# An embedding gate's products taken in three split parts from the input before its root, with the root applied as the bank is emptied

**Trace summary.** The page is one execution under the profiler, slowest core; times in us unless marked ns, Lnnn a source line. Parts: engine busy times, 40 slices in busy tenths (PEclk is TensorE's granted clock), DMA queues, the critical chain, the costliest instruction groups (busy, mean ns, idle before and its releaser), DMA issues.

```text
span 2016.6 us, 31044 instructions
## 1 busy us (share of the span) xinstructions
PE 1890.2 (94%) x12786; PEld 1669.8 (83%) x12786; DVE 1331.1 (66%) x1779; ACT 1082.7 (54%) x1601; POOL 10.4 (1%) x12
## 2 busy tenths in 40 slices
PE   7998899999999998999899899997999979899996
PEld 5887677777777768999788799986999868799995
DVE  3625999999999986555434466543678694366542
ACT  3334888988888875343334443433544462344432
POOL 0000000000000000000000000000000020000000
PEclk9998999999999999999999899998999978899998
DMA  6325899999999993553143355423597211454410
GB/s 248 126 91 201 326 368 357 366 365 357 362 360 367 361 374 128 188 188 137 63 135 128 156 195 188 176 86 125 203 106 261 101 44 64 165 209 179 173 74 21
DMA packets 56482, 409.40 MB, mean 203 GB/s; under 512 B 15360, under 2 KB 20992, under 8 KB 22160
## 3 DMA queue, kind: packets, MB, share of 16 engines
q1 hardware_dynamic: 51792, 400.51, 55.1%
q10 hardware_dynamic: 4544, 6.85, 1.1%
HBM read 406.22 MB, written 1.11 MB: 202 GB/s over the span
## 4 chain that ended last, share of the span: by engine, by line
PE 70%; DVE 25%; ACT 3%; issue 1%; DMA 0%; ACTq 0%; DVEq 0%; SPq 0%
PE wk L1566 25%; DVE ws_moe L1050 16%; PE acc L1544 13%; PE wk L359 8%; PE wk L1004 3%; PE wk L1825 3%; PE wk L365 2%; PE wk L928 2%; PE acc L894 2%; PE acc L711 1%; DVE rstd L286 1%; PE wk L314 1%; PE acc L1854 1%; DVE sq L1117 1%; DVE xp_moe L1072 1%
## 5 line engine op out<-in xcount | busy, mean ns | idle before, releaser
L1050 DVE TENSOR_TENSOR ws_moe<-ring,ws_moe 128x1024 fp32r<-128x1024 f32 x384 | 447.4, 1214 | 5.4 <-ACT ws_moe L1043 5.2
L1043 ACT ACTIVATE ws_moe<-ring 128x1024 fp32r<-128x1024 f32 x384 | 384.3, 1051 | 5.5 <-PE wk L1004 2.2
L1566 PE MATMUL wk<-hx,gu 128*128 128x256 f32 x2112 | 277.0, 289 | 4.8 <-DVE hx L1582 4.5
L1566 PEld LDWEIGHTS wk<-hx,gu 128*128 128x128 f32 x2112 | 265.7, 195 | 10.0 <-DVE hx L1582 6.7
L1004 PE MATMUL wk<-ws_moe,xp_moe 128*128 128x512 f32 x1024 | 268.1, 404 | 1.6 <-DVE xp_moe L1072 1.6
L1544 PE MATMUL acc<-hh_ffn,dn_ffn 128*128 128x256 f32 x2112 | 267.1, 283 | 0.0
L1566 PE MATMUL wk<-hx,gu_ffn 128*128 128x256 f32 x2112 | 260.6, 283 | 0.0
L1544 PEld LDWEIGHTS acc<-hh_ffn,dn_ffn 128*128 128x128 f32 x2112 | 259.5, 192 | 0.0
L1566 PEld LDWEIGHTS wk<-hx,gu_ffn 128*128 128x128 f32 x2112 | 256.6, 192 | 0.0
L1518 ACT ACTIVATE hT<-hT 128x256 f32<-128x256 f32 x88 | 36.8, 419 | 364.0 <-DVE hT L1599 364.0
L1004 PEld LDWEIGHTS wk<-ws_moe,xp_moe 128*128 128x128 f32 x1024 | 187.1, 188 | 43.4 <-issue 2.8
(11 more groups left out here) (341 smaller groups left out, 2217.9 us busy)
## 6 DMA issues: line engine op xcount, KB each, us to landing
ring<-in_u_moe SPq DMA_DIRECT2D x129, 1536.0 KB, 8.5
ring<-in_u_ffn SPq DMA_DIRECT2D x88, 1536.0 KB, 6.6
ring<-in_u_qkv SPq DMA_DIRECT2D x12, 1024.0 KB, 4.9
ring<-in_u_ple SPq DMA_DIRECT2D x8, 1280.0 KB, 5.5
ring<-in_u_in SPq DMA_DIRECT2D x9, 1024.0 KB, 4.9
ring<-in_u_glu SPq DMA_DIRECT2D x8, 1024.0 KB, 4.9
ring<-in_u_out SPq DMA_DIRECT2D x4, 1024.0 KB, 4.8
ring<-in_u_o SPq DMA_DIRECT2D x4, 1024.0 KB, 4.8
```

The source lines that it names most:

```text
L1043: e.activation(WS[:, n % NWS, 0, :], piece(x), ACT.Copy).then_inc(s.m_hi, 1)
L1050: e.tensor_tensor(WS[:, n % NWS, 1, :], piece(x), WS[:, n % NWS, 0, :].bitcast(F32), SUB).then_inc(s.m_lo, 1)
L1566: m = e.matmul(b[:, a * T:(a + 1) * T], gu_of(c, f)[:, x, a * 1024 + k * 128:a * 1024 + (k + 1) * 128], HX[:, y, k, :], start=k == 0 and a ...
```

**Timings so far.**

| | before |
|---|---|
| median of 3 runs | 2018.98 us (2018.93 to 2019.34) |
| the profiled execution | 2018.36 us, span 2016.6 us, mean granted TensorE clock 0.968 |
| TensorE matmuls busy | 1890.2 us, 94% |
| VectorE busy | 1331.1 us, 66% |
| ScalarE busy | 1082.7 us, 54% |
| L1657, L359: projections and float32 products of the last gate | 1955.51 to 1964.35, 1970.76 to 2000.11 us of the span |
| L1474, L1484: split of a 128 x 2048 weight tile, in the feed-forward | ScalarE copy 1902 ns, VectorE subtraction 2292 ns |

**Computes.**

```python
def rmsnorm_2(x, g):
    xf = x.astype(jnp.float32)
    y = xf * lax.rsqrt(jnp.mean(xf * xf, axis=-1, keepdims=True) + RMS_EPS)
    return (y * g.astype(jnp.float32)).astype(x.dtype)

    for i in range(DEPTH_2):
        ...
        x = x + FFN_RESIDUAL * rmsnorm_2(swiglu(rmsnorm_2(x, g[4]), ffn_w_in[i, 1], ffn_w_out[i, 1]), g[5])
        gate = jax.nn.sigmoid(rmsnorm_2(x, g[6]) @ ple_w_gate[i])
        x = x + rmsnorm_2(gate * (p[i] @ ple_w_proj[i]), g[7])
```

**Change tried.** The gate's products are made as the feed-forward's are. ScalarE writes the high part of `xT` times the norm's gain into `HX`, pair by pair, beside the squares; VectorE writes the low part. Each of the four weight tiles is split: the first and third into `GU0`, the second and fourth into `pw`, a new tile of the gate's area; the first already at the end of the feed-forward. TensorE makes 48 products a bank, and the sums of squares are set between the first bank's products. VectorE empties the bank by a multiplication with the inverse root into `sg`; the sigmoid is then taken in place. In the first gate the early split of the next feed-forward's tile is moved ahead of the fourth sigmoid and the fourth gated product. Names of signals that nothing used go as well.

```diff
@@ ffn_act(e, c), after the loop over f
+            if c % 2:
+
+                e.wait_ge(s.filled, K("u", c, NF - 2) + 1)
+                ple_split_hi(e, c // 2, 0)
@@ ffn_dve(e, c), after the loop over f
+            if c % 2:
+                ple_split_lo(e, c // 2, 0)
             add_dve(e, ("ffn_out", c), 0.5)
...
+        def ple_w(i, c):
+            return ple_tiles[i][2] if c % 2 else GU0
+
+        def ple_split_hi(e, i, c):
+            arrived(e, ("ple", i, c))
+            if c >= 2:
+                e.wait_ge(s.filled, K("g", i, c - 2) + 1)
+            e.activation(ple_w(i, c)[:, 0, :], tile(("ple", i, c))[:, 0:2048], ACT.Copy).then_inc(s.w_hi, 1)
+
+        def ple_split_lo(e, i, c):
+            e.wait_ge(s.w_hi, w_parts(("ple", i)) + c + 1)
+            e.tensor_tensor(ple_w(i, c)[:, 1, :], tile(("ple", i, c))[:, 0:2048], ple_w(i, c)[:, 0, :].bitcast(F32), SUB).then_inc(s.w_lo, 1)
+
         def ple_act(e, i):
             leave(e)
-            squares_act(e, ("ple", i), ("ffn", 2 * i + 1))
+            g = ng(i, 6)
+            for j in range(4):
+                x_pair(e, ("ffn", 2 * i + 1), j)
+                for k in range(2 * j, 2 * j + 2):
+                    e.activation(HX[:, 0, k, :], xT[:, k, :], ACT.Copy, scale=g[:, k:k + 1]).then_inc(s.x_hi, 1)
+                e.activation(sq[:, 2 * j:2 * j + 2, :], xT[:, 2 * j:2 * j + 2, :], ACT.Square).then_inc(s.sqk, 1)
+            enter(e, fence_of["ple", i])
+            ple_split_hi(e, i, 1)
             root(e, ("ple", i))
-            pTt, sg = ple_tiles[i]
-            enter(e, fence_of["ple", i])
+            sg = ple_tiles[i][1]
             for c in range(4):
-                k = K("g", i, c)
-                b = bank_out(e, k)
-                e.activation(sg[:, 2 * c:2 * c + 2, :], pair(b), ACT.Sigmoid).then_inc(freed[k % 4], 1)
-            if i == 0:
-                ffn_early_act(e, 2)
+                if c < 2:
+                    ple_split_hi(e, i, c + 2)
+                bank_read(e, K("g", i, c))
+                y = sg[:, 2 * c:2 * c + 2, :]
+                e.activation(y, y, ACT.Sigmoid).then_inc(s.ple_s, 1)
+                if c == 2 and i == 0:
+                    e.wait_ge(s.filled, K("g", 0, 2) + 1)
+                    ffn_early_act(e, 2)
             add_act(e, ("ple_out", i), sg, ng(i, 7), lambda j: e.wait_ge(s.ple_y, 4 * i + j + 1))
 
         def ple_pe(e, i):
...
-            sums_pe(e, ("ple", i))
+            bsq = bank_in(e, K("norm", ("ple", i)))
             for c in range(4):
-                feature_major(e, K("g", i, c), by_k(tile(("ple", i, c))[:, 0:2048]), hT,
-                              new=(lambda t: h_tile(e, ("ple", i), t)) if c == 0 else None)
+                b = bank_in(e, K("g", i, c))
+                e.wait_ge(s.w_lo, w_parts(("ple", i)) + c + 1)
+                W = ple_w(i, c)
+                for k in range(8):
+                    if c == 0 and k % 2 == 0:
+                        e.wait_ge(s.sqk, 4 * sq_at(("ple", i)) + k // 2 + 1)
+                        for j in range(k, k + 2):
+                            m = e.matmul(bsq[:, 0:T], cs("onesD"), sq[:, j, :], start=j == 0, stop=j == 7)
+                        if k == 6:
+                            m.then_inc(s.filled, 1)
+                    if c == 0:
+                        e.wait_ge(s.x_lo, x_parts(("ple", i)) + k + 1)
+                    for a in range(2):
+                        for n, (x, y) in enumerate(THREE):
+                            m = e.matmul(b[:, a * T:(a + 1) * T], W[:, x, k * 256 + a * 128:k * 256 + a * 128 + 128], HX[:, y, k, :],
+                                         start=k == 0 and a == 0 and n == 0, stop=k == 7 and n == 2, skip_group_check=True)
+                m.then_inc(s.filled, 1)
             sums_pe(e, ("ple_out", i))
 
         def ple_dve(e, i):
             leave(e)
-            pTt, sg = ple_tiles[i]
-            scaled(e, ("ple", i), hT, xT, ng(i, 6))
+            sg = ple_tiles[i][1]
+            g = ng(i, 6)
+            for k in range(8):
+                e.wait_ge(s.x_hi, x_parts(("ple", i)) + k + 1)
+                e.scalar_tensor_tensor(out=HX[:, 1, k, :], in0=xT[:, k, :], scalar=g[:, k:k + 1], in1=HX[:, 0, k, :].bitcast(F32),
+                                       op0=MUL, op1=SUB).then_inc(s.x_lo, 1)
+            enter(e, fence_of["ple", i])
+            ple_split_lo(e, i, 1)
+            row, = inverse(e, ("ple", i))
+
+            def gated(c):
+                e.wait_ge(s.ple_s, 4 * i + c + 1)
+                y = sg[:, 2 * c:2 * c + 2, :]
+                e.tensor_tensor(y, y, acc3[:, 2 * c:2 * c + 2, :], MUL).then_inc(s.ple_y, 1)
+
             for c in range(4):
-                y = sg[:, 2 * c:2 * c + 2, :]
-                bank_read(e, K("g", i, c))
-                e.tensor_tensor(y, y, acc3[:, 2 * c:2 * c + 2, :], MUL).then_inc(s.ple_y, 1)
-                if c == 2 and i == 0:
-                    ffn_early_dve(e, 2)
+                k = K("g", i, c)
+                b = bank_out(e, k)
+                e.tensor_tensor(sg[:, 2 * c:2 * c + 2, :], pair(b), bc(row, 2), MUL).then_inc(freed[k % 4], 1)
+                if c < 2:
+                    ple_split_lo(e, i, c + 2)
+                if c in (1, 2):
+                    gated(c - 1)
+                if c == 2:
+                    gated(2)
+                    if i == 0:
+                        ffn_early_dve(e, 2)
+            gated(3)
             add_dve(e, ("ple_out", i))
```

More of the change, by code:

```diff
@@ L80, in __call__, with __init__, then @@
         return self.place[name if len(name) > 1 else name[0]]
+class Tally:
+    def __init__(self):
+        self.base, self.n = {}, 0
+    def then(self, name, n):
+        self.base[name], self.n = self.n, self.n + n
+    def __call__(self, name):
+        return self.base[name]
 class Scr:
@@ L107 @@
     "E gl_in gl cum expN glc expE mixed vz S P nrm qz gm "
-    "logits wrg xg rc gex gexd e2 e2d M flag late h2 sel m_hi m_lo m_used m_gl m_fold m_sil m_act m_tr m_mh m_mhl "
+    "wrg xg rc gex gexd e2 e2d M flag sel m_hi m_lo m_used m_gl m_fold m_sil m_act m_tr m_mh m_mhl "
     "m_last m_yl m_y m_gat m_xh m_xl m_gt m_G m_comb m_shift "
     "f_gh f_gl f_dh f_dl f_xh f_xl f_xs f_g f_s f_p f_hh f_hl f_dn f_end "
-    "ple_y "
-    "rvec rv lamt lame zq q2 kf V S2 P2 o2 o2n "
+    "x_hi x_lo w_hi w_lo ple_s ple_y "
+    "rv lamt lame zq S2 P2 o2 o2n "
     "ld_cb ld_cc ld_e ld_bt4 ccz dtx tB rx fr sn ab abw ld_ri eB eX cw cX cX3 cb cbd tab rm th W drive y_ gelu vfull vfree "
-    "b_filled b_inv b_cT b_pick b_row b_sil b_hid b_dn b_end"
+    "b_filled b_inv b_pick b_sil b_hid b_dn b_end"
 ).split()
@@ L202, in program @@
                    ("ffn_out", 3), ("ple", 1), ("ple_out", 1))
+        x_parts, w_parts = Tally(), Tally()
+        x_parts.then(("ple", 0), 8)
+        w_parts.then(("ple", 0), 4)
+        x_parts.then(("ple", 1), 8)
+        w_parts.then(("ple", 1), 4)
         g_at = Order()
@@ L347, in add_dve @@
             plus(3)
-        h_at = {"attn": 0, "mem": 1, "qkv": 2, ("ple", 0): 3, "ssm": 4, ("ple", 1): 5}
+        h_at = {"attn": 0, "mem": 1, "qkv": 2, "ssm": 3}
         def feature_major(e, k, w, rhs, n=2, new=None):
@@ L1617, in ple_area @@
         def ple_area(i):
-            sg, _, pTt = area(f"_ple{i}", ("sg", [128, 8, T], F32), ("pad", [128, FFN_AREA - 8 * T], F32), ("pt", [128, 2, T], F32))
-            return pTt[:, :, :], sg[:, :, :]
+            pw, sg, _, pTt = area(f"_ple{i}", ("pw", [128, 2, 2048], F32R), ("sg", [128, 8, T], F32),
+                                  ("pad", [128, FFN_AREA - 4096 - 8 * T], F32), ("pt", [128, 2, T], F32))
+            return pTt[:, :, :], sg[:, :, :], pw
         ple_tiles = [ple_area(i) for i in range(2)]
@@ L1647, in ple_pe @@
             leave(e)
-            pTt, sg = ple_tiles[i]
+            pTt = ple_tiles[i][0]
             e.wait_ge(s.ld_p, 16 * (i + 1))
@@ L1666, in ple_dve @@
             leave(e)
-            pTt, sg = ple_tiles[i]
-            scaled(e, ("ple", i), hT, xT, ng(i, 6))
-            for c in range(4):
-                y = sg[:, 2 * c:2 * c + 2, :]
-                bank_read(e, K("g", i, c))
-                e.tensor_tensor(y, y, acc3[:, 2 * c:2 * c + 2, :], MUL).then_inc(s.ple_y, 1)
-                if c == 2 and i == 0:
-                    ffn_early_dve(e, 2)
+            sg = ple_tiles[i][1]
[11 more added lines that the diff above has]
+                e.tensor_tensor(y, y, acc3[:, 2 * c:2 * c + 2, :], MUL).then_inc(s.ple_y, 1)
+            for c in range(4):
+                k = K("g", i, c)
[10 more added lines that the diff above has]
+            gated(3)
             add_dve(e, ("ple_out", i))
```

**Outcome.** The kernel now needs 0.8% less time.

| | before | after |
|---|---|---|
| median of 5 runs | 2018.98 us (2018.79 to 2023.44) | 2005.16 us (1998.52 to 2006.71) |
| the profiled execution | 2018.36 us, span 2016.6 us | 1999.74 us, span 1997.9 us |
| TensorE matmuls, weight loads | 12786 each | 12914 each |
| mean granted TensorE clock | 0.968 | 0.971 |

The ratio is 0.992, interval 0.9904 to 0.9937: faster by 13.8 us where 19.5 were forecast. The time lies inside the range, near its upper end. But executions of the changed kernel lie up to 8.2 us apart, and the one with a trace took 1999.74 us.

The account below looks back on a forecast made before the run. TensorE was taken as the limit in both embedding gates, with holes around it. Gains of 8.5 us (last gate) and 11.7 us (first) took 2018.98 to 1998.8 us; with slack 1999.5 us, range 1995 to 2007.

Parts of the forecast that it names:

- the gates' 20.2: Both embedding gates: 8.5 us gained in the last and 11.7 us in the first, 20.2 us together.
- 2.96 us of waiting for the root: Last gate, behind the sums of squares: TensorE's 2.96 us wait goes, as products start from the unscaled split input.
- 23.04 us of split products: Each gate's four banks: 192 split matmuls at 5.76 us per 48 take 23.04 us, replacing 29.33 us in float32.
- 0.69 us for the pass that brings in the root: Ahead of the last sigmoid: one added pass over the bank, priced at 0.69 us by the gated product's shape.
- 3.2 us of the next feed-forward's early split: First gate: the next feed-forward tile's early split now lies under the fourth bank, gaining 3.2 us more there.
- two or three us for slack: Allowance of two or three us between banks and at the start of the products.
- The strongest way to the other side: Gates: copies and subtractions queue behind root and sigmoids, banks wait for splits in series, 39.8 us for four; 2032 us; slower 0.04.

Follow-up runs that it names:

- the six later executions of the changed kernel: The changed kernel run once more, nothing else changed, to see a second trace; 2001.35 us median of 6 (1995.09 to 2005.98), ratio 0.9919.

**Why the range held, and where the forecast was too good.**

**The gates came out as forecast.** The time fell because each gate's products start without waiting for the root and are made of split products: 9.3 us less a gate. It fell by 13.8 us and not by the gates' 20.2 because TensorE's own instructions came late in another stage. The prediction took 2.96 us of waiting for the root off the path, and put 23.04 us of split products in the place of 29.33 us of float32 ones: 9.3 us a gate. Measured, from the projection's start to the last product: 44.60 us before, 35.32 after, 9.28 less in the last gate, and 9.30 in the first. The prediction added 0.69 us for the pass that brings in the root, and 0.89 us were added behind the last bank: the pass took 0.70 us, and the output norm's sums of squares behind it 5.38 us instead of 3.69, at a lower granted clock (0.77 over the 7.5 us around them, 1.00 before). That nearly all of this slowing fell beside ScalarE's work is luck; the prediction did not look at it. The prediction moved 3.2 us of the next feed-forward's early split under the fourth bank of the first gate: from its start to its first scaled output that gate is 11.8 us shorter, 11.85 - 9.30 = 2.55 us more than its products account for, which is 3.2 less the new pass. Together 20.2 us forecast and 11.8 + 8.4 = 20.2 us in the trace.

**One step in it was put down to the wrong part.** The prediction had 3.0 us of the 9.3 from the late root and 6.3 from the split. With the late root alone and float32 products the gate took 39.92 us to its last product: 4.68 us from the late root, 4.60 from the split. In the kernel before, the first float32 bank lasted 8.7 us, from 1970.76 to the start of its eviction at 1979.48, and the next one 6.8, as ScalarE's lines in the timeline of that kernel show (start us, us, engine, line, operation, [idle before, releaser]):

```profile
1979.48 1.28 ACT L1641 ACT_TABLE_LOAD   x1 [11.16 <-PE wk L359]
...
1986.32 0.60 ACT L1641 ACTIVATE sg_ple<-wk 128x512 f32<-128x512 f32 x1 [4.95 <-PE wk L359]
```

That bank followed a hole of 2.96 us, and the granted clock was 0.50 in its first 2.97 us and 1.00 behind them. With no hole in front of it the clock was 1.00 from the sums of squares on, and the slow bank is gone. So this hole ahead of TensorE cost its own length and 1.7 us more. The sum of the two terms came out all the same, since the 29.33 us that the prediction replaced had the slow start in them.

**The step that failed was what the sum left out.** The prediction held all outside the gates for unchanged, and kept two or three us for slack between the banks and at the start of the products. No such slack was used; the loss lies some 110 us behind the first gate, in the third feed-forward, where TensorE waits for its own instructions. That the median still lies inside the range is luck: the range had room for another loss than the one that came. While the kernel scatters the state space's factors to DRAM as 8192 packets of 4 bytes, a 16384-byte packet of the instruction queue took 2.6 to 5.1 us instead of 0.95 and started some 9 to 12 us later than in the same kernel without these packets (1487.5 and 1490.3 us in two traces, 1478.4 without). The change adds 131 TensorE instructions in the first gate, and so moved the point at which a packet is needed. In two traces TensorE stood 2.02 and 2.05 us at one and the same instruction, and in one of them the granted clock was 0.50 behind the hole, which cost 1.6 us more. In both the packet landed when TensorE had already passed the 17152nd of its recorded instructions (67 x 256); in the traces without a hole each late packet landed ahead of such a multiple of 256.

Three runs show that this is the cause. With the same bytes scattered as 256 packets, in 1.0 us and not 24, the changed kernel took 1996.22 us (1995.48 to 1997.01), where as it is its eleven executions ranged from 1995.09 to 2006.71 us; the kernel before did not move by this (2017.65 us, ratio 0.9999). With the scatter as it is, and 62 TensorE instructions of no effect set behind the first gate, it took 1996.97 us (1995.88 to 1997.81). With the change in the last gate alone, which leaves TensorE's instructions up to there as they were, 2009.23 us (2008.31 to 2010.6). Clear of the hole the change is worth 2017.65 - 1996.22 = 21.4 us by the medians, and 2017.21 - 1997.01 = 20.2 us by the two executions with a trace.

**The strongest way to the other side did not come.** It had every bank wait for its weights' split in series, and the kernel take 2032 us. The split of the third tile ended 1.3 us before its bank began, and the last three banks and the end of the first stand in the chain as one piece of 18.73 us.

**What stays open.** No trace caught an execution near 2006 us; the traced ones lost 3.6 and 2.05 us, and the median of the first five lies some 9 us above the kernel without 4-byte packets. That the long ones have a longer hole at the same place is argued from the runs in which the spread is gone with the 4-byte packets, not seen. In both traces TensorE went on only 2.7 and 2.0 us after the packet had landed; what takes that time is not shown. The run with 62 added instructions was on another chip than the six later executions of the changed kernel, and the changed kernel was not run beside it; the kernel before took 2018.78 us there and 2018.5 on the other. Why a packet that falls into the middle of the scatter waits longer than one near its ends (in the kernel before two packets took 4.66 and 4.64 us and started some 5 and 3 us later than with the 256 packets, and no hole came of it) was not tried.

**What to carry to other kernels.**

Where the input's norm is a factor per column of the output, multiply the input before its root is known and bring the root in as the bank is emptied: the wait goes, and here the stretch at the lower clock that followed it went too. Price what a change does to the length of an engine's program too: a hole with "issue" as its releaser in the middle of equal instructions, and a spread of some us among executions, are the signs of late instructions, and the packet records of the instruction queue tell whether it is so. Write small scatters to DRAM in rows where that can be done: here one element a packet held up more than its own transfer.

**What the runs showed of the hardware.**

- Instruction packets are held up by data packets. 16384 bytes took 0.95 us as a rule, and up to 6.22 us during a scatter of 8192 packets of 4 bytes; the same 32 KB as 256 packets of 128 bytes were through in 1.0 us (1468.5 to 1469.5 us of one trace) and no instruction packet fell into that time, where the 4-byte packets came densely for some 24 us.
- Where TensorE's instructions fall in their packets can be worth several us: 62 added instructions of no effect brought the ratio to the kernel before from 0.9919 (0.9904 to 0.9935) to 0.9892 (0.9876 to 0.9909), medians of 2001.35 and 1996.97 us.
- A short hole can cost more than its length, by the granted clock. After a hole of 2.02 us the next 21 matmuls took 4.12 us in one trace (granted clock 0.50, the 1.2 GHz level, in the first 3.34 us), after one of 2.05 us in another trace of the same kernel they took 2.66 us (granted clock 1.00). In the kernel before, after holes of 2.96 us in both gates, it was 0.50 in the next 3.04 and 2.97 us.
